# Second gate buffers, a split output projection, a written-out last period and bf16 GLA logits in a hybrid mixer layer

### Which function is being tuned?

```python
h = rms_norm(x, norm_g)                                  # x (8, 4096, 1024)
u_lru, q_gla, k_gla, v_gla, g_lr, q_xa, gate = split(h @ w_in)
u = causal_depthwise_conv(u_lru, conv_w, conv_b)         # width 4
y_lru = rg_lru(u, w_a, b_a, w_i, b_i, lam)               # h_t = a_t h_(t-1) + bx_t
logit = g_lr @ w_g2 + b_g                                # rank 16 -> 256
log_alpha = log_sigmoid(logit) / 16                      # decay of the GLA state
y_gla = gla(q, k, v, log_alpha); y_gla = rms_norm per head
y_xa = softmax(q_xa @ km.T / sqrt(128)) @ vm             # km, vm from rms_norm(mem) @ w_mem_kv
y = concat(y_lru, y_gla, y_xa) * silu(gate)              # width 2048
out = rms_norm(x + y @ w_out, final_norm_g)
```

### Which lines change?

The arithmetic, the buffers and the output projection; `...` marks what is left out.

```diff
-    nc = bass.Bass("TRN2", target_bir_lowering=False)
+    nc = bass.Bass("TRN2", target_bir_lowering=False, dynamic_dma_scratch_size=8192)
...
-        WG4 = sb("WG4", [128, 256])
+        WGH = sb("WGH", [128, 2, 256], BF16)
-        SGX = sb("SGX", [128, 8, T], BF16)
+        SGX = [sb("sgx%d" % i, [128, 8, T], BF16) for i in range(2)]
-        LM = sb("LM", [128, 2, 2, T])
+        LM = sb("LM", [128, NLM, 2, T])
-        GLR = sb("GLR", [128, T])
+        GLH = sb("GLH", [128, T], BF16)
+        GLX = sb("GLX", [128, T], BF16)
...
             def lo(t):
                 for kc in range(2):
-                    m = e.matmul(out=PB[b][:, kc * T:(kc + 1) * T], lhsT=WG4[:, kc * 128:(kc + 1) * 128], rhs=GLR[:, :], start=True, stop=True)
+                    for part in range(2):
+                        m = e.matmul(out=PB[b][:, kc * T:(kc + 1) * T], lhsT=WGH[:, part, kc * 128:(kc + 1) * 128], rhs=GLX[:, :], start=(part == 0), stop=(part == 1))
...
-            def out(t, j, nh):
+            def outa(t, j, nh):
                 b = begin(("out", t, j, nh), RA, (d_add, NSUB * t + j + 1) if nh else None)
-                for fc in range(16):
+                for fc in range(8):
                     if fc == 0:
                         e.wait_ge(y_lru, 8 * (t + 1))
-                        e.wait_ge(ld_w2, 16 * 3)
+                    if fc % 4 == 0:
+                        e.wait_ge(ld_w2[fc // 4], 16)
...
+            def outb(t, j, nh):
+                b, _ = slot["out", t, j, nh]
+                for fc in range(8, 16):
                     if fc == 8:
                         e.wait_ge(y_gla, NSUB * t + j + 1)
                         e.wait_ge(d_w2g, 2)
                     if fc == 12:
                         e.wait_ge(y_xa, NSUB * t + j + 1)
+                        e.wait_ge(ld_w2[2], 16)
...
             def silu(t, p):
-                if p < 4 and t >= 2:
+                if t >= 2:
                     e.wait_ge(*filled("out", t - 2, NSUB - 1, 1))
-                if p >= 4 and t >= 1:
-                    e.wait_ge(*filled("out", t - 1, NSUB - 1, 1))
...
-                e.activation(out=GLR[:, :], in_=PB[b][:, 0:T], func=AF.Identity, bias=pv(PV_GB)).then_inc(free[b], 1)
+                e.activation(out=GLH[:, :], in_=PB[b][:, 0:T], func=AF.Copy).then_inc(a_glh, 1)
+            def glx(t):
+                e.scalar_tensor_tensor(out=GLX[:, :], in0=GLH[:, :], scalar=pv(PV_NM), in1=PB[b][:, 0:T], op0=ALU.mult, op1=ALU.add).then_inc(free[b], 1)
...
             def nx(t):
-                e.tensor_scalar(out=NX[:, :, :], in0=PB[b][:, :].rearrange("p (c t) -> p c t", c=2), scalar1=-1.0, scalar2=40.0, op0=ALU.mult, op1=ALU.min).then_inc(d_nx, 1)
+                for kc in range(2):
+                    m = e.tensor_scalar(out=NX[:, kc, :], in0=PB[b][:, kc * T:(kc + 1) * T], scalar1=dp(24 + kc), scalar2=40.0, op0=ALU.add, op1=ALU.min)
+                m.then_inc(d_nx, 1)
```

In each group of 32 rows of GLX the first 16 hold the bf16 value of g and the other 16 its remainder; glx runs on VectorE, and cum(t) is cut in two as nx(t) is. LM goes from two buffers to three. The weights are split into WGH once, a bf16 value and its bf16 remainder, each in all 128 rows. Periods 0 and 1 have new lists on every engine. The opening of TensorE's list and of VectorE's:

```diff
             e.wait_ge(ld_cst, 16)
-            e.wait_ge(ld_wai, 16)
-            e.wait_ge(ld_wg, 16)
             e.wait_ge(p_init, 1)
             tr(0, 0)
             tr(0, 1)
             u(0, 0)
             u(0, 1)
+            u(0, 2)
             glr(0)
-            lo(0)
-            u(0, 2)
             lg(0, 0)
...
             xn(0, 1)
+            hte(0, 1)
             taps(0, 0, 1)
+            msq(0)
+            sqa(1, 0)
+            sqa(1, 1)
...
+            w2g(0)
+            upd(0, 2)
+            mve(1)
             taps(1, 0, 1)
...
+            upd(0, 3)
             w2g(1)
```

```diff
+            o(15, 0)
+            ones(15, 0)
+            o(15, 1)
+            outa(15, 0, 0)
+            outa(15, 0, 1)
+            outa(15, 1, 0)
+            ones(15, 1)
+            outb(15, 0, 0)
+            outb(15, 0, 1)
+            pvm(15, 1)
+            outa(15, 1, 1)
+            outb(15, 1, 0)
+            outb(15, 1, 1)
```

More of the change, by code:

```diff
@@ new lines, in pe_program @@
+                    outa(t - 1, 0, 1)
+            lg(14, 3)
+            outb(13, 0, 1)
+            pvm(13, 1)
+            sc(14, 0, 1)
+            u(14, 6)
+            outa(13, 1, 0)
+            q(14)
+            lg(14, 4)
+            u(14, 7)
+            outb(13, 1, 0)
+            kv(14)
+            g(14, 4)
+            g(14, 2)
+            lg(14, 5)
+            g(14, 7)
+            att(14, 0)
+            outa(13, 1, 1)
+            outb(13, 1, 1)
+            lg(14, 6)
+            g(14, 5)
@@ new lines, in pe_program @@
+            lg(14, 7)
+            g(14, 6)
+            g(14, 3)
+            att(14, 1)
+            glr(15)
+            sc(14, 1, 0)
+            u(15, 0)
+            sc(14, 1, 1)
+            u(15, 1)
+            v(15, 0)
+            lo(15)
+            o(14, 0)
+            xq(15, 0)
+            u(15, 2)
+            ones(14, 0)
+            pvm(14, 0)
+            g(15, 1)
+            g(15, 0)
+            v(15, 1)
+            lg(15, 0)
+            o(14, 1)
+            xq(15, 1)
@@ new lines, in pe_program @@
+            lg(15, 1)
+            u(15, 3)
+            lg(15, 2)
+            outa(14, 0, 0)
+            ones(14, 1)
+            u(15, 4)
+            outb(14, 0, 0)
+            u(15, 5)
+            sc(15, 0, 0)
+            outa(14, 0, 1)
+            lg(15, 3)
+            k(15)
+            u(15, 6)
+            lg(15, 4)
+            outb(14, 0, 1)
+            q(15)
+            pvm(14, 1)
+            lg(15, 5)
+            sc(15, 0, 1)
+            u(15, 7)
+            outa(14, 1, 0)
@@ new lines, in pe_program @@
+            outb(14, 1, 0)
+            kv(15)
+            outa(14, 1, 1)
+            outb(14, 1, 1)
+            lg(15, 6)
+            g(15, 2)
+            g(15, 7)
+            lg(15, 7)
+            att(15, 0)
+            sc(15, 1, 0)
+            g(15, 3)
+            att(15, 1)
+            g(15, 6)
+            pvm(15, 0)
+            g(15, 5)
+            g(15, 4)
+            sc(15, 1, 1)
+            o(15, 0)
+            ones(15, 0)
+            o(15, 1)
+            outa(15, 0, 0)
@@ L824, in act_program @@
-            xc(1, 1)
-            for t in range(T0, NT + 2):
+            for t in range(T0, NT - 1):
                 if 0 <= t - 2 < NT:
@@ new lines, in act_program @@
+            gln(13, 1)
+            el(14, 0)
+            gex(13, 1)
+            ex(14, 0)
+            eqk(14)
+            pe_(14, 0, 0)
+            th(14, 3)
+            ea(14, 1)
+            em(14, 1)
+            tap0(14, 6)
+            pe_(14, 0, 1)
+            tap0(14, 7)
+            el(14, 1)
+            th(14, 4)
+            sqo(13, 0)
+            silu(14, 4)
+            silu(14, 2)
+            th(14, 5)
+            ea(14, 2)
+            ex(14, 1)
+            silu(14, 7)
@@ new lines, in act_program @@
+            em(14, 2)
+            th(14, 6)
+            th(14, 7)
+            sqo(13, 1)
+            silu(14, 6)
+            silu(14, 5)
+            silu(14, 3)
+            glrc(15)
+            ea(14, 3)
+            tap0(15, 0)
+            el(14, 2)
+            tap0(15, 1)
+            em(14, 3)
+            pe_(14, 1, 0)
+            ex(14, 2)
+            gsq(14, 0)
+            pe_(14, 1, 1)
+            gln(14, 0)
+            tap0(15, 2)
+            xc(15, 0)
+            vc(15, 0)
@@ new lines, in act_program @@
+            el(14, 3)
+            enx(15)
+            gex(14, 0)
+            ex(14, 3)
+            lnx(15)
+            silu(15, 1)
+            silu(15, 0)
+            vc(15, 1)
+            th(15, 0)
+            gsq(14, 1)
+            xc(15, 1)
+            th(15, 1)
+            tap0(15, 3)
+            th(15, 2)
+            ea(15, 0)
+            gln(14, 1)
+            em(15, 0)
+            eqk(15)
+            tap0(15, 4)
+            tap0(15, 5)
+            gex(14, 1)
+            el(15, 0)
@@ new lines, in act_program @@
+            th(15, 3)
+            ex(15, 0)
+            ea(15, 1)
+            tap0(15, 6)
+            pe_(15, 0, 0)
+            th(15, 4)
+            em(15, 1)
+            th(15, 5)
+            tap0(15, 7)
+            ea(15, 2)
+            el(15, 1)
+            em(15, 2)
+            ex(15, 1)
+            el(15, 2)
+            pe_(15, 0, 1)
+            ex(15, 2)
+            sqo(14, 0)
+            th(15, 6)
+            silu(15, 7)
+            silu(15, 2)
+            th(15, 7)
@@ L1096, in dve_program @@
             taps(0, 4, 5)
+            hte(1, 1)
+            iu(0, 2)
+            mxn(0)
+            taps(0, 6)
+            mxn(1)
             iu(0, 3)
             cum(0)
+            iu(0, 4)
+            glx(1)
             cscan(0)
-            mxn(1)
+            taps(0, 7)
+            qz(0)
+            iu(0, 5)
+            kd(0)
+            mte(1)
+            vc(0, 0)
             scan(0, 0)
-            taps(0, 6)
-            kd(0)
-            qz(0)
-            iu(0, 4)
             scan(0, 1)
+            vc(0, 1)
@@ L1219, in dve_program @@
                     taps(t, 4, 5)
```

(208 more changed lines are left out.)

811 lines of the change are left out of this document (453 added, 358 removed).

### What did one profiled run look like?

How to read it: one execution, slowest core, us unless ns; L and a number is a source line. 1 busy time by engine, 2 the same in 40 slices (tenths; PEclk the granted TensorE clock), 3 DMA queues, 4 the chain that set the end, 5 groups by cost and what they waited for, 6 DMA issues and landing times.

```text
span 977.4 us, 26485 instructions; the slowest of 8 cores (974.0 to 977.4 us)
## 1 busy us (share of the span) xinstructions
PE 879.7 (90%) x7104; PEld 629.7 (64%) x7104; DVE 694.9 (71%) x1320; ACT 825.8 (84%) x1603; POOL 431.3 (44%) x830
## 2 busy tenths in 40 slices
PE   0366678999999999999999999999999999999966
PEld 0245465777677676767776776767677767767642
DVE  1154345968687887879686878777787868787782
ACT  1376647999998999999999989999999999898971
POOL 2032232536445362535364453726363644445261
PEclk9978889999999999999999999999999999999988
DMA  9799944314233232414142332334151423413021
GB/s 198 164 155 180 182 73 117 109 53 115 66 93 88 82 91 59 119 39 102 53 114 67 93 88 83 99 56 115 39 117 37 115 66 93 88 40 87 29 76 55
DMA packets 89772, 90.25 MB, mean 92 GB/s; under 512 B 74144, under 2 KB 74528, under 8 KB 87584
## 3 DMA queue, kind: packets, MB, share of 16 engines
q1 hardware_dynamic: 87184, 73.06, 28.2%
q0 software_dynamic: 2448, 15.50, 9.9%
HBM read 69.44 MB, written 16.78 MB: 88 GB/s over the span
## 4 chain that ended last, share of the span: by engine, by line
PE 79%; issue 5%; DMA 5%; ACT 4%; DVE 4%; POOL 1%; DVEq 0%; SPq 0%; ACTq 0%; POOLq 0%
PE pb L247 31%; PE pb L375 20%; PE pb L234 12%; PE pb L263 5%; DMA MX<-mem 3%; PE pb L301 2%; DMA W2G<-w 2%; PE pb L360 1%; PE pb L241 1%; PE pb L349 1%; PE pb L242 1%; ACT LA L612 1%; PE pb L309 1%; PE pb L335 1%; PE pb L332 1%
## 5 line engine op out<-in xcount | busy, mean ns | idle before, releaser
L247 PE MATMUL pb<-ht,W 128*128 128x256 bf16 x3072 | 367.4, 275 | 8.2 <-DVE IU L959 2.8
L247 PEld LDWEIGHTS pb<-ht,W 128*128 128x128 bf16 x3072 | 300.4, 99 | 59.3 <-issue 15.0
L945 DVE SCALAR_TENSOR_TENSOR LU<-pb,PV,LU 128x256 f32<-128x256 f32 x384 | 171.0, 480 | 109.9 <-ACT LU L595 95.4
L234 PE MATMUL pb<-ht,W 128*128 128x259 bf16 x1024 | 138.7, 281 | 6.3 <-issue 2.7
L1269 POOL TENSOR_TENSOR LM<-LM,IU 128x256 f32<-128x256 f32 x128 | 92.8, 740 | 88.3 <-ACT LM L629 88.2
L375 PE MATMUL pb<-W,sgl 128*128 128x512 bf16 x512 | 122.6, 383 | 3.1 <-POOL sgl L1277 3.1
L375 PE MATMUL pb<-W,SGX 128*128 128x512 bf16 x512 | 122.1, 382 | 0.0
L234 PEld LDWEIGHTS pb<-ht,W 128*128 128x128 bf16 x1024 | 99.5, 100 | 34.9 <-issue 13.1
L967 DVE TENSOR_TENSOR_SCAN LM<-LA,HST,LM 128x256 f32<-128x256 f32 x128 | 94.3, 765 | 10.7 <-POOL LM L1269 10.1
L595 ACT ACTIVATE LU<-pb,PV 128x256 f32<-128x256 f32 x128 | 70.7, 557 | 31.3 <-PE pb L234 31.1
L1277 POOL TENSOR_TENSOR sgl<-sgl,LM 128x256 bf16<-128x256 bf16 x128 | 94.4, 738 | 0.0
(11 more groups left out here) (113 smaller groups left out, 1556.9 us busy)
## 6 DMA issues: line engine op xcount, KB each, us to landing
xl<-x SPq DMA_DIRECT2D x64, 512.0 KB, 5.4
out<-xl SPq DMA_DIRECT2D x32, 512.0 KB, 3.0
W<-w POOLq DMA_DIRECT2D x12, 1024.0 KB, 17.7
WKV<-wkv POOLq DMA_DIRECT2D x2, 1024.0 KB, 28.7
W2G<-w SPq DMA_DIRECT2D x2, 1024.0 KB, 15.0
MX<-mem SPq DMA_DIRECT2D x2, 512.0 KB, 19.7
NGB<-rows SPq DMA_DIRECT2D x1, 512.0 KB, 9.0
WAI<-wai POOLq DMA_DIRECT2D x1, 512.0 KB, 16.4
```

What stands on the lines that cost most here:

```text
L234: m = e.matmul(out=PB[b][:, 0:T + 3], lhsT=W1[:, P_L + c // 4, dc, (c % 4) * 128:(c % 4 + 1) * 128], rhs=HT[t % 2][:, dc, HALO - 3:HALO + ...
L247: m = e.matmul(out=PB[b][:, off + i * T:off + (i + 1) * T], lhsT=W1[:, piece, dc, (c0 + i) * 128:(c0 + i + 1) * 128], rhs=HT[t % 2][:, dc, ...
L945: m = e.scalar_tensor_tensor(out=LU[:, n % 4, :], in0=PB[b][:, kk:kk + T], scalar=pv(PV_CONVW + 4 * c + kk), in1=LU[:, n % 4, :], op0=ALU. ...
```

### What were the times without the change?

| | |
|---|---|
| median of 3 runs | 979.69 us (979.67 to 980.62) |
| profiled execution, its own time | 978.97 us |
| span of the profiled execution | 977.4 us on the slowest core (974.0 to 977.4) |
| busy share of the span | PE 90%, ACT 84%, DVE 71%, POOL 44% |
| granted TensorE clock, mean of the dies | 0.971 and 0.977 |

### What happened to the run time?

New time over old: 0.9884, so faster.

| | before | changed |
|---|---|---|
| time | 979.68 us median of 4 | 968.41 us |
| ratio to before | | 0.9884, 95% interval 0.9865 to 0.9904 |
| profiled span, slowest core | 977.4 us | 966.9 us |
| PE, ACT, DVE busy, us | 879.7, 825.8, 694.9 | 868.2, 788.2, 716.4 |

The changed kernel is 1.2% faster, 11.3 us, where 28.7 us had been forecast. Three of its four runs had the cores of one die at a lower clock (median of all four 1050.53 us) and are left out of the ratio.

A forecast was written before the change was run, and what follows sets the result against it. Between 175 and 920 us TensorE's own work was taken as the bound, busy 737.7 of 745 us. From 979.7 us, 8 (logits), 15 (opening) and 6 (end) came off: 950.7 us, predicted as 951 us, range 937 to 966 us.

The forecast's parts named there:

- The logits, 8 us forecast: In the loop: four bf16 matmuls take 0.44 us where fp32 records took 0.95 us, giving 8 us over sixteen periods.
- a period gives 0.5 us: In each loop period, the shorter logits were to save 0.5 us, because TensorE's own work sets the period.
- one late release a period: Rival, in the reordered loop: 3 us lost in each of 13 periods, 39 us, giving 990 us; slower by over 0.2%: 0.10.
- The opening, 15 us forecast: Before 175 us: moved squares, a dropped wait and reordered work were to recover 15 of TensorE's 72.6 idle us.
- the weights still have to come: In the opening: weights must still be loaded, so the gain was put at 15 us, not 40.
- The end, 6 us forecast: At the end, 18.4 of 58 us idle: the written-out period and first halves issued ahead of GLA give 6 us.
- Second gate buffers, nothing forecast in the middle: In the middle of the kernel: second gate buffers were to give nothing, as little is idle there.

### Why was the prediction right in direction and wrong in size?

The change was forecast to make the kernel faster by 28.7 us, to 951 us (937 to 966 us); it took 968.4 us, 11.3 us less than before, ratio 0.9884 (0.9865 to 0.9904). The main cause of the gap of 17.7 us is a stall of TensorE that the new lists brought into the loop: 0.8 us on average in 12 of its 13 periods, 9.6 us in all, more than the shorter logits gave back. With one instruction of VectorE moved out of the stretch (fin, the 1.25 us final scaling of the tile before) and nothing else changed, the kernel took 954.5 us, 13.9 us less than the changed kernel. That it then lies inside the forecast range is in part luck: against the kernel before, its opening is 8.7 us shorter where 15 us were forecast, its 13 periods 10.7 us shorter, and its end 4.2 us where 6 us were. The second cause is the opening, which gave half of its term.

**The logits, 8 us forecast, in the loop: nothing gained.** The size of the work was right: TensorE passed from the logits to the next instruction in 0.44 us where the fp32 form took 0.95 us. The step that failed is "a period gives 0.5 us", with nothing in the sum for a wait that the new lists might bring. It holds where TensorE's own work sets the period, and that was read from the kernel before; in the changed one TensorE waited for GpSimd's bf16 cast of a block of u behind the logits in 12 of 13 periods, so what was saved ahead of the wait made it longer. The 13 periods from 2 to 14 together went from 697.4 us to 700.1 us, while TensorE's work in them fell by 5.3 us. Putting the fp32 logits back into the changed kernel, which also took the 0.47 us remainder pass off VectorE, cost nothing (967.3 us) and halved the wait (9.6 us to 4.8 us in all). In the kernel before, the bf16 logits alone gave 3.6 us, ratio 0.9963 (0.9946 to 0.9980): where that stall does not stand, too, only part of the 8 us came, and why is open.

**That one late release a period might cost 3 us each was named as the strongest way to slower.** The kind was right; it was about 1 us, and it took the gain rather than turning the result. ScalarE was suspected, with a lane of 57 us almost full (the period was 53.6 us long before the change), but the release came from GpSimd, held up by VectorE. While fin ran, the copy of one column that takes 0.19 us took 1.09 us. With fin placed behind the two instructions that had followed it, it fell beside the cast, which took 1.49 us instead of 0.40 us, and the kernel took 971.7 us. So it is the overlap that made the cast late. The place of fin in VectorE's own list cost as well: with the cast moved clear of fin instead, where it took 0.40 us, the kernel took 971.6 us, as the score matmul behind then waited for a bank that a VectorE product behind fin frees, and with both moves it took 977.6 us, with 13.9 us of waits for a bank that another VectorE instruction behind fin frees. Only fin ahead of the whole stretch took all of these away; how its gain divides between the hold on GpSimd and VectorE's list was not measured. The Trainium skill, in "SBUF — State Buffer", section "SBUF: two separate sides", calls the port pair of VectorE and GpSimd an exclusive lock that a VectorE operation with two SBUF inputs takes against a GpSimd operation that reads SBUF, for the whole instruction. The traces agree: fin reads its tile and the norm weights FGB, both in SBUF, and the two held instructions start 0.20 and 0.05 us after it and end within 0.3 us of its end.

**The opening, 15 us forecast: 7.1 us.** The gain is real (period 2 begins its low-rank projection at 181.4 us instead of 188.5 us), but the estimate of 15 us was twice what came: of the 72.6 us for which TensorE was idle in the first 175 us, 68.9 us are left. Moving mem's squares off ScalarE took away TensorE's wait of 11.5 us ahead of the first logits, but the load of mem stayed in the chain: TensorE now waited 5.1 us for VectorE's taps, which stand behind the squares. The new order of loads also put the norm weights of mem (MGB), issued at 40.1 us and landing at 72.8 us, in VectorE's way for 17.4 us. That looked like the missing half and was not: with MGB loaded earlier the kernel took 967.6 us, as TensorE then waited 20.5 us for the DMA transpose of GLA's keys (KD). Issued at 67.2 us or at 86.3 us, it landed at 102 us both times, when the long run of weight loads was over (the DMA engines were busy for 96% or more of each 25 us from 25 to 100 us). That fits "the weights still have to come", but no run shows that the weight loads hold it: in the kernel before, with the DMA engines 98% busy, it landed 13.9 us after its issue at 80.5 us. What the wait costs depends on what stands behind it: with period 0's GLA state matmuls (kv(0)) and their updates moved behind the keys of mem and two blocks of u, beside the earlier MGB, the kernel took 962.6 us and the loop began at 175.6 us instead of 181.3 us.

**The end, 6 us forecast: 6.1 us.** From the low-rank projection of period 15 to the end 91.5 us became 85.4 us. In seven other runs with the same end it took 86.8 to 87.3 us, 4.2 to 4.7 us less than before, so the close match is partly luck. Which part of it gave that (written-out lists, the output projection in halves, the halved final scaling) was not tried apart.

**Second gate buffers, nothing forecast in the middle.** The loop shows no gain, but they were not tried apart from the new order of the lists, so what they are worth stays open.

### What carries over to other kernels?

When work is taken off the engine that seems to set the time, look in the new trace for a wait behind it that comes once a period; if one is there, the saving can go into it: here 5.3 us less work gave no time. Ask of such a wait not only what precedes the late instruction in its list but how long its neighbours took: an instruction of GpSimd at several times its usual length beside a long one of VectorE is a sign of a collision. Here moving the long one to a stretch where GpSimd had nothing urgent gave 13.9 us, and three reorderings within the crowded stretch lost 3 to 9 us.

If a load or transpose lands at the same time whenever it is issued, as this one did for issues at 67.2 and 86.3 us, issuing it earlier gives nothing; put independent work ahead of whoever waits for it.

### What did the runs show of the hardware?

A 128x1 copy of GpSimd took 0.19 us alone, 0.49 us beside a scan of VectorE and 1.09 us beside its 128x1024 fp32 scalar_tensor_tensor; a 128x256 cast took 0.40 us, and 1.49 us beside that scalar_tensor_tensor. A 128x2 tensor_scalar of GpSimd took 0.19 us in the median of 15, and 1.18 us in the median with the scalar_tensor_tensor moved beside it. A DMA transpose that took 2.6 us in the median of the changed kernel landed 13.9 to 35.1 us after its issue while the weight loads ran (13.9 us in the kernel before, 15.6 us in the changed one, 34.2 and 35.1 us where it was issued at 69.8 and 67.2 us). Four bf16 matmuls of 256 columns (value and remainder) held TensorE for 0.44 us where two fp32 ones held it for 0.95 us.
